# X loaded tile by tile, cross attention by head, and the expert rows fetched ahead of the next stage's parts

### Which function is being tuned?

```python
def reference(x, mem, ...):                 # first block, then second block
    h = rms_norm(x, norm_mix)               # sliding-window attention and mLSTM side by side
    proj = h @ w_in
    x = x + concat([att(proj), mlstm(proj)]) @ w_out
    q = rms_norm(x, norm_cross) @ w_cq      # cross attention, 4 heads of 128
    k, v = rms_norm(mem, norm_mem) @ w_ckv
    x = x + softmax(q @ k.T / sqrt(128)) @ v @ w_co
    # 32 experts, 2 per token, chosen in two levels
    g_sel = argmax(x @ w_rg + b_rg); top_v, top_i = top_k(e_logits[g_sel], 2)
    x = x + sum(gate * (silu(xe @ w_g[e]) * (xe @ w_u[e])) @ w_d[e])
    x = rms_norm(x, norm_final)
    # second block: half-weighted swiglu (2816 wide), mixer A, swiglu,
    #               swiglu, mixer B, swiglu, final rms_norm
```

### What does the change do?

- X is loaded as two tiles with a signal each; the first three parts are loaded ahead of the constants. `mem`, its gain, the table for the relative bias and the attention's small tables move to GpSimd's queue, behind a wait for part 1. Both tiles are transposed and split before parts 0 and 1 are split and used.
- In cross attention the sums of the exponentials are inverted and applied head by head, the transposes of the shares start after two heads, ScalarE copies the second tile's turned queries and VectorE the first tile's turned shares; two splits and the router weights' low half are placed elsewhere among these steps.
- The router's group weight is computed in a buffer of its own, behind the ranks; VectorE's two splits after the router wait until GpSimd has issued the first gather.
- ScalarE writes out pair 14 one split earlier. The four additions of `yy` stand ahead of the last three splits of the expert stage, and SyncE loads no part of f0 before `yy` has landed.

The declarations of the new signals and buffers and the same edits in the fallback path are left out; `slots_ranks` and `slots_lists` are the two halves of the former `slots_vector`.

```diff
+def enter_half(pe, k, m, t, nn, h, xg=None):
+    src = k.xg_ if xg is None else xg
+    pe.wait_ge(*m.v.at(f"xg{t}.{nn}"))
+    for j in range(4):
+        o = 512 * nn + 128 * j
+        mm = pe.transpose(k.bank(entry_bank(h, t, nn), 128, 128 * j), src[:, t, o:o + 128], k.ident)
+    mm.then_inc(*m.pe.up(f"xt{t}.{nn}"))
 def enter_tensor(pe, k, m, t, h, xg=None):
-    src = k.xg_ if xg is None else xg
     for nn in T:
-        pe.wait_ge(*m.v.at(f"xg{t}.{nn}"))
-        for j in range(4):
-            o = 512 * nn + 128 * j
-            mm = pe.transpose(k.bank(entry_bank(h, t, nn), 128, 128 * j), src[:, t, o:o + 128], k.ident)
-        mm.then_inc(*m.pe.up(f"xt{t}.{nn}"))
+        enter_half(pe, k, m, t, nn, h, xg)
...
-def first_rows(pe, k, m, i, h, xg=None):
+def first_rows(pe, k, m, i, h, entered=False):
     g = 4 - h
     for t, p in ((0, 0), (0, 1), (1, 0), (1, 1)):
@@ -605,8 +611,8 @@
             mm = rows_of(pe, k.bank(g + t), k.XT, kk, t, w, j, 0, 512, kk == 0, kk == 7)
         if t:
             mm.then_inc(*k.w_used.up(i + p))
-        if (t, p) == (0, 0):
-            enter_tensor(pe, k, m, 1, h, xg)
+        if (t, p) == (0, 0) and not entered:
+            enter_tensor(pe, k, m, 1, h)
...
-    enter_tensor(pe, k, m, 0, 0, k.xs1)
+    for t in T:
+        enter_tensor(pe, k, m, t, 0, k.xs1)
     i = k.at["in"]
-    first_rows(pe, k, m, i, 0, k.xs1)
+    first_rows(pe, k, m, i, 0, True)
     pe.wait_ge(*k.d["rows"].at("convw"))
     pe.transpose(bank(7, 40), k.rows[0:40, :], k.ident[0:40, 0:40]).then_inc(*m.pe.up("gc"))
-    pe.wait_ge(*k.d["b"].at("rtab"))
+    pe.wait_ge(*k.d["rel"].at("hot"))
...
     def cross_scores(t):
-        pe.wait_ge(*c.v.at(f"qt{t}"))
+        pe.wait_ge(*(c.s if t else c.v).at(f"qt{t}"))
         for h in range(4):
             mm = pe.matmul(PS[:, 1024 + 2048 * t + 256 * h:1280 + 2048 * t + 256 * h],
                            lhsT=k.qcT[:, h, 128 * t:128 * t + 128], rhs=k.kcT[:, h, :], start=True, stop=True)
         mm.then_inc(*c.pe.up(f"sc{t}"))
     def turn_p(t):
-        pe.wait_ge(*c.v.at(f"p{t}"))
         for n in range(8):
+            if n % 4 == 0:
+                pe.wait_ge(*c.v.at(f"p{t}.{n // 2 + 1}"))
             o = 1024 + 2048 * t + 128 * n
             mm = pe.transpose(PS[:, o:o + 128], k.Lc[:, t, n // 2, 128 * (n % 2):128 * (n % 2) + 128], k.ident)
         mm.then_inc(*c.pe.up(f"pt{t}"))
     def cross_values(t):
-        pe.wait_ge(*c.s.at(f"pT{t}"))
+        pe.wait_ge(*(c.s if t else c.v).at(f"pT{t}"))
         for h in range(4):
             for j in range(2):
                 mm = pe.matmul(bank(t, 128, 128 * h), lhsT=k.vc[:, j, 128 * h:128 * h + 128],
@@ -927,8 +936,9 @@
         mm.then_inc(*c.pe.up(f"o{t}"))
     query(0, 0)
-    enter_tensor(pe, k, c, 1, CROSS_BANKS, k.xsc)
+    enter_half(pe, k, c, 1, 0, CROSS_BANKS, k.xsc)
     query(1, 0)
+    enter_half(pe, k, c, 1, 1, CROSS_BANKS, k.xsc)
     query(0, 1)
...
-            enter_gain(v, k, m, t, nn, k.d["x"].at("x"), k.d["gmix"].at("gmix"), k.gmix, k.xs1)
-    enter_low(v, k, m, 0, 0)
+            enter_gain(v, k, m, t, nn, k.d[f"x{t}"].at(t), k.d["gmix"].at("gmix"), k.gmix, k.xs1)
+    for t in T:
+        enter_low(v, k, m, t, 0)
     split_lo(v, k, 0)
-    enter_low(v, k, m, 1, 0)
     split_lo(v, k, 1)
...
-    split_lo(v, k, k.after[i])
-    v.wait_ge(*k.moe.s.at("wrh"))
-    v.tensor_tensor(k.wrp[1], k.wr, k.wrp[0].bitcast(F32), ALU.subtract).then_inc(*k.moe.v.up("wrl"))
     v.wait_ge(*c.g.at("rs1"))
     v.tensor_scalar(k.r128, k.rstd, 128 ** -0.5, None, ALU.mult).then_inc(*c.v.up("r128"))
-    def queries(t):
-        v.wait_ge(*c.pe.at(f"qt{t}"))
-        v.tensor_copy(k.qcT[:, :, 128 * t:128 * t + 128], bank(4 + t).rearrange("p (h s) -> p h s", h=4)).then_inc(
-            *c.v.up(f"qt{t}"))
     def largest(t):
         m4 = k.mx[:, 4 * t:4 * t + 4]
@@ -1207,12 +1209,12 @@
         v.wait_ge(*c.v.at(f"mx{t}"))
         v.tensor_scalar(m4, m4, k.r128[:, t:t + 1], -1.0, ALU.mult, ALU.mult).then_inc(*c.v.up(f"nm{t}"))
-    def shares(t):
-        d = k.dn[:, 8 + 4 * t:12 + 4 * t]
-        v.wait_ge(*c.s.at(f"ex{t}"))
-        v.reciprocal(d, d).then_inc(*c.v.up(f"dr{t}"))
-        v.wait_ge(*c.v.at(f"dr{t}"))
-        v.tensor_tensor(k.Lc[:, t], k.Lc[:, t], wide(d, 4, 256), ALU.mult).then_inc(*c.v.up(f"p{t}"))
+    def share(t, h):
+        d = k.dn[:, 8 + 4 * t + h:9 + 4 * t + h]
+        v.wait_ge(*c.s.at(f"ex{t}.{h}"))
+        v.reciprocal(d, d).then_inc(*c.v.up(f"dr{t}.{h}"))
+        v.wait_ge(*c.v.at(f"dr{t}.{h}"))
+        v.tensor_scalar(k.Lc[:, t, h, :], k.Lc[:, t, h, :], d, None, ALU.mult).then_inc(*c.v.up(f"p{t}.{h}"))
     def low(t):
         h, l = [x[:, 0:4, 128 * t:128 * t + 128] for x in XT]
@@ -1220,13 +1222,22 @@
         v.tensor_tensor(l, bank(t).rearrange("p (h s) -> p h s", h=4), h.bitcast(F32), ALU.subtract).then_inc(
             *c.v.up(f"ol{t}"))
-    queries(0)
-    queries(1)
+    v.wait_ge(*c.pe.at("qt0"))
+    v.tensor_copy(k.qcT[:, :, 0:128], bank(4).rearrange("p (h s) -> p h s", h=4)).then_inc(*c.v.up("qt0"))
+    split_lo(v, k, k.after[i])
     largest(0)
+    share(0, 0)
     largest(1)
-    shares(0)
+    for h in range(1, 4):
+        share(0, h)
+    share(1, 0)
+    v.wait_ge(*c.pe.at("pt0"))
+    v.tensor_copy(k.pcT[:, 0].rearrange("p a b -> p (a b)"), PS[:, 1024:2048]).then_inc(*c.v.up("pT0"))
+    for h in range(1, 4):
+        share(1, h)
     split_lo(v, k, k.after[i + 1])
-    shares(1)
+    v.wait_ge(*k.moe.s.at("wrh"))
+    v.tensor_tensor(k.wrp[1], k.wr, k.wrp[0].bitcast(F32), ALU.subtract).then_inc(*k.moe.v.up("wrl"))
     low(0)
     low(1)
...
-    for name, dst, src in (("sink", k.sink, a["att_sinks"].broadcast_to([128, 8])),
-                           ("bgate", k.bgate, a["b_gates"].broadcast_to([128, 8])),
-                           ("brg", k.brout[:, 0:4], a["b_router_group"].broadcast_to([128, 4])),
-                           ("bre", k.brout[:, 4:36], a["b_router_expert"].broadcast_to([128, 32])),
-                           ("alibi", k.alibi_flat, a["cst"][:, KEPT_W:KEPT_W + 2048]), ("hot", k.hot, a["hot"][0:32]),
-                           ("rtab", k.rtab[0:32, :], a["rel_table_2"])):
-        s.dma_start(dst, src).then_inc(*k.d["b"].up(name))
     i = k.at["in"]
-    enter_high(s, k, m, 0, 0)
+    for t in T:
+        enter_high(s, k, m, t, 0)
     split_hi(s, k, 0)
-    enter_high(s, k, m, 1, 0)
     split_hi(s, k, 1)
...
+    s.wait_ge(*c.pe.at("qt1"))
+    s.activation(k.qcT[:, :, 128:256], bank(5).rearrange("p (h s) -> p h s", h=4), ACT.Copy).then_inc(*c.s.up("qt1"))
     for t in T:
         s.wait_ge(*c.v.at(f"nm{t}"))
         for h in range(4):
             o = 1024 + 2048 * t + 256 * h
-            ex = s.activation(k.Lc[:, t, h, :], PS[:, o:o + 256], ACT.Exp, bias=k.mx[:, 4 * t + h:4 * t + h + 1],
-                              scale=k.r128[:, t:t + 1], accum_out=k.dn[:, 8 + 4 * t + h:9 + 4 * t + h])
-        ex.then_inc(*c.s.up(f"ex{t}"))
+            s.activation(k.Lc[:, t, h, :], PS[:, o:o + 256], ACT.Exp, bias=k.mx[:, 4 * t + h:4 * t + h + 1],
+                         scale=k.r128[:, t:t + 1], accum_out=k.dn[:, 8 + 4 * t + h:9 + 4 * t + h]).then_inc(
+                *c.s.up(f"ex{t}.{h}"))
     split_hi(s, k, k.after[i + 1])
-    def turned_p(t):
-        s.wait_ge(*c.pe.at(f"pt{t}"))
-        s.activation(k.pcT[:, t].rearrange("p a b -> p (a b)"), PS[:, 1024 + 2048 * t:2048 + 2048 * t],
-                     ACT.Copy).then_inc(*c.s.up(f"pT{t}"))
     def high(t):
         s.wait_ge(*c.pe.at(f"o{t}"))
         s.activation(XT[0][:, 0:4, 128 * t:128 * t + 128], bank(t).rearrange("p (h s) -> p h s", h=4),
                      ACT.Copy).then_inc(*c.s.up(f"oh{t}"))
-    turned_p(0)
     high(0)
-    turned_p(1)
+    s.wait_ge(*c.pe.at("pt1"))
+    s.activation(k.pcT[:, 1].rearrange("p a b -> p (a b)"), PS[:, 3072:4096], ACT.Copy).then_inc(*c.s.up("pT1"))
     high(1)
...
 def first_gpsimd(g, k):
     m, a, M, c = k.first, k.a, k.memory, k.cross
+    g.wait_ge(*k.d_w[1].at(1))
+    g.dma_start(k.mem, a["mem"][0].rearrange("(t p) n -> p t n", p=128)).then_inc(*k.d["mem"].up("mem"))
     g.dma_start(k.gmem, a["norm_mem"].broadcast_to([128, 1024])).then_inc(*k.d["gmem"].up("gmem"))
-    g.dma_start(k.mem, a["mem"][0].rearrange("(t p) n -> p t n", p=128)).then_inc(*k.d["mem"].up("mem"))
+    g.dma_start(k.rtab[0:32, :], a["rel_table_2"]).then_inc(*k.d["rel"].up("rtab"))
+    g.dma_start(k.hot, a["hot"][0:32]).then_inc(*k.d["rel"].up("hot"))
+    for name, dst, src in (("sink", k.sink, a["att_sinks"].broadcast_to([128, 8])),
+                           ("bgate", k.bgate, a["b_gates"].broadcast_to([128, 8])),
+                           ("brg", k.brout[:, 0:4], a["b_router_group"].broadcast_to([128, 4])),
+                           ("bre", k.brout[:, 4:36], a["b_router_expert"].broadcast_to([128, 32])),
+                           ("alibi", k.alibi_flat, a["cst"][:, KEPT_W:KEPT_W + 2048])):
```

(66 more changed lines are left out.)

### What did one profiled run look like?

The page is one execution under the profiler, slowest core; times in us unless marked ns, Lnnn a source line. Parts: engine busy times, 40 slices in busy tenths (PEclk is TensorE's granted clock), DMA queues, the critical chain, the costliest instruction groups (busy, mean ns, idle before and its releaser), DMA issues.

```text
span 1918.2 us, 21616 instructions
## 1 busy us (share of the span) xinstructions
PE 1799.3 (94%) x8862; PEld 1501.0 (78%) x8862; DVE 1295.8 (68%) x1224; ACT 1032.6 (54%) x1060; POOL 162.5 (8%) x142
## 2 busy tenths in 40 slices
PE   5999679999999999799999899999999998999997
PEld 4988567888877887588889788887888787678886
DVE  3676579999999998655458655546554769555553
ACT  3554458888888897444333454425443544334432
POOL 1001010111101100000000000000000129000000
PEclk9999879999999999899999999999999999999999
DMA  8744269999999999355555255555555767246551
GB/s 297 212 159 164 86 258 393 405 416 409 413 403 407 413 414 417 145 189 180 193 195 172 102 183 179 187 187 188 191 181 176 256 209 257 83 160 209 190 184 43
DMA packets 72059, 455.64 MB, mean 238 GB/s; under 512 B 12149, under 2 KB 12597, under 8 KB 20624
## 3 DMA queue, kind: packets, MB, share of 16 engines
q1 hardware_dynamic: 59024, 423.87, 58.7%
q0 software_dynamic: 11904, 28.62, 5.1%
q10 hardware_dynamic: 1024, 1.69, 0.3%
HBM read 454.23 MB, written 14.16 MB: 244 GB/s over the span
## 4 chain that ended last, share of the span: by engine, by line
PE 74%; DVE 9%; DMA 8%; ACT 4%; issue 2%; POOL 2%; POOLq 0%; ACTq 0%; SPq 0%; DVEq 0%
PE PS L435 20%; PE PS L437 20%; PE PS L436 20%; PE PS L1510 7%; DMA ring<-in_wt 6%; DVE wl L430 5%; PE PS L1516 2%; ACT wh L421 2%; PE PS L2086 1%; DMA yy<-y_d 1%; POOL vv L2706 1%; POOL vv L2708 1%; PE PS L1501 1%; PE PS L2580 1%; ACT yr L1827 1%
## 5 line engine op out<-in xcount | busy, mean ns | idle before, releaser
L430 DVE TENSOR_TENSOR wl<-ring,wh 128x2048 fp32r<-128x2048 f32 x356 | 816.3, 2299 | 361.8 <-ACT wh L421 361.5
L421 ACT ACTIVATE wh<-ring 128x2048 fp32r<-128x2048 f32 x356 | 674.5, 1903 | 320.2 <-PE PS L437 276.4
L435 PE MATMUL PS<-wh,XTh 128*128 128x512 f32 x1048 | 417.9, 399 | 21.0 <-DVE wl L430 17.6
L437 PE MATMUL PS<-wh,XTl 128*128 128x512 f32 x1048 | 410.9, 392 | 0.0
L436 PE MATMUL PS<-wl,XTh 128*128 128x512 f32 x1048 | 410.9, 392 | 0.0
L435 PEld LDWEIGHTS PS<-wh,XTh 128*128 128x128 f32 x1048 | 198.6, 189 | 65.3 <-DVE wl L430 21.3
L437 PEld LDWEIGHTS PS<-wh,XTl 128*128 128x128 f32 x1048 | 198.3, 189 | 42.6
L436 PEld LDWEIGHTS PS<-wl,XTh 128*128 128x128 f32 x1048 | 198.7, 190 | 39.3
L1510 PE MATMUL PS<-wh,xgT 128*128 128x512 f32 x384 | 156.7, 408 | 1.4 <-DVE xgT L1696 1.4
L1510 PE MATMUL PS<-wl,xgT 128*128 128x512 f32 x384 | 152.3, 397 | 0.0
L435 PE MATMUL PS<-wh,hTh 128*128 128x512 f32 x352 | 137.6, 391 | 0.0
(11 more groups left out here) (414 smaller groups left out, 2481.4 us busy)
## 6 DMA issues: line engine op xcount, KB each, us to landing
ring<-in_wt SPq DMA_DIRECT2D x400, 1024.0 KB, 6.9
xtmp<-in_norm_g POOLq DMA_DIRECT2D x6, 512.0 KB, 5.3
bb<-in_b_b_in POOLq DMA_DIRECT2D x12, 256.0 KB, 5.1
toep<-frow POOLq DMA_DIRECT2D x1, 2048.0 KB, 48.0
y_d<-in_zero POOLq DMA_DIRECT2D x1, 2048.0 KB, 28.7
yy<-y_d POOLq DMA_DIRECT2D x4, 512.0 KB, 12.4
bb<-in_b_ln_g POOLq DMA_DIRECT2D x6, 256.0 KB, 5.3
bb<-in_b_ln_b POOLq DMA_DIRECT2D x6, 256.0 KB, 6.6
```

The lines of the kernel that those rows point to most:

```text
L421: s.activation(k.pieces(i)[0], k.raw(i), ACT.Copy).then_inc(*k.w_hi.up(i))
L430: v.tensor_tensor(l, k.raw(i), h.bitcast(F32), ALU.subtract).then_inc(*k.w_lo.up(i))
L435: pe.matmul(o, lhsT=left[0], rhs=right[0], start=first, stop=False)
L437: return pe.matmul(o, lhsT=left[1], rhs=right[0], start=False, stop=final)
```

### How long did it take before?

| | |
|---|---|
| median of 3 runs | 1916.74 us (1915.1 to 1919.98) |
| the profiled execution's own time | 1920.0 us |
| its span in the profile | 1918.2 us |
| mean granted clock of TensorE | 0.976 of full speed |
| TensorE busy | 1799.3 us (94%) |
| VectorE busy | 1295.8 us (68%) |
| ScalarE busy | 1032.6 us (54%) |

### What happened to the run time?

The edit saved 1.2% of the run time.

The changed kernel takes 1894.9 us in the median (1892.08 to 1897.42), the kernel before, with one more run than above, 1918.4 us; the ratio is 0.988, 95% interval 0.986 to 0.990. The profiled execution has a span of 1892.1 us against 1918.2.

The account below looks back on a forecast made before the run. TensorE (94% busy) was taken to bound the kernel, so its waits count: 10 + 5 + 1 + 8 = 24 us off 1916.7 gives 1893 us, 8 times in 10 within 1884 to 1903.

Parts of the forecast that it names:

- Start: Up to 48 us: memory rows held back until part 1 lands, both tiles turned first; about 10 us less.
- a second wait: Up to 48 us, TensorE's 11.1 us wait for the low halves of parts 0 and 1, expected to vanish.
- Cross attention: Waits for turned queries (2.9 us) and shares (3.3 us) shrink as a split leaves the path; about 5 us less.
- Router: In routing, two small operations leave the chain and splits wait until the gather is issued; about 1 us less, an estimate.
- Experts to f0: End of the experts: yy loads take 8 us instead of 19.16, additions run under last products; about 8 us less.
- The returning wait: At the experts' end, part of the gain returns as a wait for the split queued behind yy's additions; unsized.
- the slower outcome: yy still needs 19 us, additions hold up the last down part's split, start gains nothing: 1924 us; chance of slower 0.02.
- The stage between: The expert stage, between the places touched, runs at the same pace wherever it starts; no size given.

### Why was the prediction right, and where a step of it was not?

Forecast was 1893 us (1884 to 1903), faster; measured 1894.9 us, 23.5 us less than before. The main cause is that TensorE stands still for less time in four places, where a transfer, a split or a small operation that was not needed yet stood ahead of one that was: its idle time in the profiled executions fell from 118.9 to 96.3 us, 22.6 of the 26.1 us between them. Of the 26.1, 9.0 lie in the start, 4.3 in cross attention, 4.3 in the router and its gather, and 8.6 in the step from the experts to f0.

**Start, forecast 10 us, measured 9.0.** The size was near, and its reason partly wrong. I had put the gain down to holding the memory rows back until part 1 has landed, some 5 us, together with turning both tiles first, which ends a second wait. Part 0 did land 4.9 us sooner (about 10.3 us instead of 15.3), the first products started 4.2 us sooner, and the second wait of 4.8 us went. But TensorE then waited 2.5 us for the table of the relative bias. With GpSimd's wait for part 1 alone taken out, the kernel took 1892.8 us, the same within its interval: part 0 landed at 13.2 us and the first products started 2.1 us later, but the table was there in time. So the hold buys about two of the 4.2 us and pays them back; where I had allowed one or two us of loss out of ten, it nets nothing. What I had left out, the clock, made up for it: with only one wait ahead of the products, some 13 fewer of them start at the pace of half clock, about 2.6 us by an estimate (13 times 0.43 - 0.23). So the nearness of this term is partly luck. The order counts: with tile 1 turned after the first product again, the first scores start 4.6 us later (1898.7 us in one run; the start scatters by 2.6 us over five executions of the same code), since TensorE waits 4.9 us there for part 1's low half and then works at half the clock (0.50 granted in 25 to 30 us, that is 1.2 of 2.4 GHz; the changed kernel has 1.00 there). What X by tile, three parts ahead of the constants and the move to GpSimd's queue are worth was not tried alone.

**Cross attention, forecast 5 us, measured 4.3.** Right. With one split and the router weights' low half put back ahead of the turned queries, the stage takes 43.8 us in one run, between 41.2 after and 45.5 before; the other 1.7 us were not taken apart. TensorE's waits in the stage (for the shares, for the turned queries, for the turned shares) fall from 3.3, 2.9 and 2.3 us to 2.4, 0.7 and 1.3.

**Router, forecast 1 us, measured 4.3: the step that was mis-sized.** I counted two small operations off the chain. They stood behind a wait: VectorE waited 1.93 us for an exponential that ScalarE ran after two copies of 1024 columns, and everything for the ranks stood behind it. With the weight in a buffer of its own and its sum moved behind the ranks, that wait and the two operations are gone, 2.3 us; no run put this alone back, but the wait of 1.93 us and the two operations of 0.16 and 0.17 us add up to it. The line was in the trace of the kernel before:

```profile
237.19 0.16 DVE L1626 TENSOR_REDUCE small<-wk 128x2 f32<-128x8 f32 x1 [1.93 <-ACT wk L1778]
```

The other 2.0 us are the gather. It took 2.64 us on GpSimd before and takes 1.10 now, and rows land 3.5 us after its start instead of 7.8; with VectorE's splits let loose again (one run) it took 2.71 and landed after 9.1, and the first expert product came 3.3 us later. Of the 5.6 us by which it landed later, 1.6 are GpSimd's own time; how the other 4 divide between descriptors and the loads that the splits set off stays open. Holding the splits costs part of this: TensorE now waits 3.7 us for VectorE's low half of the gathered rows, which it did for 1.4 before.

**Experts to f0, forecast 8 us, measured 8.6.** Right in its mechanism and near in size. The last load of yy takes 7.25 us instead of 19.16, near the 8 that I had given it alone, and the last scatter starts 2.8 us earlier against the last hidden rows. The returning wait that I named is there: 3.9 us for the split queued behind the additions. Two runs bound the parts. Without the hold on f0's loads yy takes 17.32 us, TensorE stops for 13.9 us in the last expert, and the kernel takes 1904.8 us. With the hold, but the additions behind the splits, it takes 1899.6 us. This step, from the last hidden rows to the first product of f0, is 29.2 us long before the change and 22.5 after; with the hold but without the early additions it is 25.7, so the hold brings gain by itself. The early additions do not: they need an early yy, and without it the step is 34.0 us, 4.8 longer than before the change. That is the mechanism of the slower outcome that I had named, though the kernel as a whole stayed faster. What the forecast left out is the clock. Before, TensorE waited 9.6 us in one piece and the first products of f0 ran at half speed: from the first of them to the second transposes are 4.6 us, and 2.9 after the change. The busy time and granted clock of TensorE, before and after, around the first products of f0:

```profile
781.00:786.00 5.00, 3.72 (x9) 0.50 0.09 10
```

```profile
757.00:762.00 5.00, 3.38 (x17) 1.00 0.30 126
```

**The stage between.** I had said that the expert stage runs at its pace wherever it starts. It does: 494.7 us before and 495.4 after, from the first expert product to the last hidden rows. So a lead gained ahead of it arrives whole behind it.

The sum of the four forecasts, 24 us, stands between 23.5 us in the medians and 26.1 in the spans: the router's 3.3 us and the last step's 0.6 too few are partly made up by 1.7 us too many in the start and cross attention. That part of the nearness is luck.

### What carries over to other kernels?

At a stage change ask which transfer the next dependent step needs, and make the prefetch of later work wait for it; but check that what is held back is not needed soon after, since in the start here the hold came out at nothing. An operation moved ahead of others in an in-order queue is only safe if its data come early: with the move and without the hold the step was 4.8 us longer than before, and with the hold the move brought 3.2. When a small operation on a chain carries an idle time in the trace, price the idle time and not the operation, and look at the clock behind every wait that is removed.

### What did the runs show of the hardware?

An indirect gather issued by GpSimd took 1.10 us with VectorE idle and 2.64 to 2.71 us while VectorE ran a subtraction of two SBUF operands (128x2048). The Trainium skill, page "SBUF — State Buffer", section "Who interferes with whom", says that a VectorE instruction with two SBUF inputs contends with a GpSimd instruction that reads SBUF; the three traces agree with it, for a gather whose row numbers are read from SBUF. Later gathers fit as well: 2.55 us beside such a subtraction in the changed kernel, 0.99 us in the kernel before with a subtraction that reads PSUM.

The moment at which the granted clock falls and rises moves from execution to execution of the same code. From the products with `sel` to those behind the convolution (the ones with `cv`) the kernel takes 12.3 to 12.4 us in three profiled executions (before, after and one experiment), 10.8 us in one, and 9.1 us in four; the changed kernel's granted clock is 0.72 in its 12.4 us, and 1.00 in the same stretch of one that took 9.1. A difference of 3 us between two single executions can be this alone.
